# Gated linear attention with both exponentials taken inside 64-token chunks: three sets of products in place of nine

## The diff under test

The levels 0 to 6 become one set of products: `x0` holds q times exp(b - reference) and `x1` holds k times exp(reference - b), where the reference is b at the end of the chunk of 64 tokens before. The levels of 64 and of 128 stay as they were (`x2`, and `x0` again). The attention gets functions of its own, with 5 steps and the 4 of the products with v. The other user of `decay_attention`, layer 3, keeps it.

```diff
+    def gla_attention(self):
+        m, e = self.m, self.e
+        o, Ac = m.l2_ee, m.l2_ac
+        x0, x1, x2 = m.l2_e
+        for n in range(3):
+            self.wait_ge("gla_diff", n)
+            if n == 0:
+                e.activation(x1, x0, ACT.Exp, scale=-1.0).then_inc(*self.up("da_exp", "gla", "k"))
+            x = x2 if n == 1 else x0
+            e.activation(x, x, ACT.Exp).then_inc(*self.up("da_exp", "gla", n))
+            yield
+        yield
+        self.wait_ge("da_mm", "gla", 2, 0)
+        b = self.bank("da_mm", "gla", 2, 0)
+        e.activation(Ac[:, :], b.t, ACT.Copy).then_inc(*self.up("da_cross", "gla", frees=[b]))
+        yield
+        for tt in range(2):
+            for g in range(0, 4, 2):
+                yield
+                self.wait_ge("da_o", "gla", tt, g)
+                b = self.bank("da_o", "gla", tt, g)
+                e.activation(o[:, tt, g * 256:(g + 2) * 256], b.t, ACT.Copy).then_inc(
+                    *self.up("da_out", "gla", tt, g, frees=[b]))
...
-        yield from self.decay_attention("gla", m.l2_ee, 4, 256, m.l2_e, m.l2_ac)
+        yield from self.gla_attention()
...
-            for g in range(0, nh, 2 if tag == "gla" else 4):
-                yield
+            yield
...
+    def gla_attention(self):
+        m, e = self.m, self.e
+        b, At, q, k = m.l2_b[:, :], m.l2_at[:, :], m.l2_q[:, :], m.l2_k[:, :]
+        x0, x1, x2 = m.l2_e
+        chunks = lambda ap: ap.rearrange("p (h c n) -> p h c n", h=4, c=4)
+        pairs = lambda ap, h: ap.rearrange("p (m n) -> p m n", n=2 * h)
+        self.wait_ge("gla", "cum", 3)
+        e.tensor_tensor(chunks(x0)[:, :, 1:4, :], chunks(b)[:, :, 1:4, :], bc(chunks(b)[:, :, 0:3, 63:64], [128, 4, 3, 64]),
+                        SUB)
+        e.tensor_copy(chunks(x0)[:, :, 0, :], chunks(b)[:, :, 0, :]).then_inc(*self.up("gla_diff", 0))
+        B = pairs(b, 64)
+        ref = bc(B[:, :, 63:64], [128, 8, 64])
+        e.tensor_tensor(pairs(x2, 64)[:, :, 0:64], ref, B[:, :, 0:64], SUB)
+        e.tensor_tensor(pairs(x2, 64)[:, :, 64:128], B[:, :, 64:128], ref, SUB).then_inc(*self.up("gla_diff", 1))
+        e.memset(At, 0.0).then_inc(*self.up("da_zero", "gla"))
+        yield
+        self.wait_ge("evicted", "l2_q", 0, 1)
+        self.wait_ge("evicted", "l2_k", 0, 1)
+        self.wait_ge("da_exp", "gla", 0)
+        e.tensor_tensor(x1, x1, k, MUL)
+        e.tensor_tensor(x0, x0, q, MUL).then_inc(*self.up("gla_mul", 0))
+        self.wait_ge("da_exp", "gla", 1)
+        e.tensor_tensor(pairs(x2, 64)[:, :, 0:64], pairs(x2, 64)[:, :, 0:64], pairs(k, 64)[:, :, 0:64], MUL)
+        e.tensor_tensor(pairs(x2, 64)[:, :, 64:128], pairs(x2, 64)[:, :, 64:128], pairs(q, 64)[:, :, 64:128], MUL).then_inc(
+            *self.up("gla_mul", 1))
+        yield
+        for n in range(2):
+            for g in range(2):
+                self.wait_ge("da_mm", "gla", n, 4 * g)
+                if n:
+                    self.wait_ge("da_put", "gla", 0, g)
+                else:
+                    self.wait_ge("da_zero", "gla")
+                bk = self.bank("da_mm", "gla", n, 4 * g)
+                mask = m.lev(6) if n else m.tri
+                e.copy_predicated(At[:, g * 512:(g + 1) * 512].rearrange("p (i t) -> p i t", i=4),
+                                  bc(mask.bitcast(I32).unsqueeze(1), [128, 4, 128]),
+                                  bk.t.rearrange("p (i t) -> p i t", i=4)).then_inc(
+                    *self.up("da_put", "gla", n, g, frees=[bk]))
+            if n == 0:
+                B = pairs(b, 128)
+                ref = bc(B[:, :, 127:128], [128, 4, 128])
+                e.tensor_tensor(pairs(x0, 128)[:, :, 0:128], ref, B[:, :, 0:128], SUB)
+                e.tensor_tensor(pairs(x0, 128)[:, :, 128:256], B[:, :, 128:256], ref, SUB).then_inc(
+                    *self.up("gla_diff", 2))
+            yield
+        self.wait_ge("da_exp", "gla", 2)
+        e.tensor_tensor(pairs(x0, 128)[:, :, 0:128], pairs(x0, 128)[:, :, 0:128], pairs(k, 128)[:, :, 0:128], MUL)
+        e.tensor_tensor(pairs(x0, 128)[:, :, 128:256], pairs(x0, 128)[:, :, 128:256], pairs(q, 128)[:, :, 128:256],
+                        MUL).then_inc(*self.up("gla_mul", 2))
+        yield
+        for i in range(4):
+            yield
...
-        yield from self.decay_attention("gla", m.l2_q[:, :], m.l2_k[:, :], b[:, :], 4, m.l2_e, at, ("gla", "cum", 3),
-                                        ("evicted", "l2_q", 0, 1), ("evicted", "l2_k", 0, 1))
+        yield from self.gla_attention()
...
+    def gla_attention(self):
+        m = self.m
+        At, Ac, v = m.l2_at, m.l2_ac, m.l2_vt
+        x0, x1, x2 = m.l2_e
+        yield
+        for n, (l, r) in enumerate(((x1, x0), (x2, x2), (x0, x0))):
+            yield
+            self.wait_ge("gla_mul", n)
+            for g in range(0, 8 if n < 2 else 4, 4):
+                bk = self.take("ps", "da_mm", "gla", n, g)
+                for i in range(4):
+                    x, y = (g + i, g + i) if n < 2 else (2 * (g + i), 2 * (g + i) + 1)
+                    t = self.mm(bk.t[:, i * 128:(i + 1) * 128], inst(l, x), inst(r, y), start=i == 0)
+                t.then_inc(*self.up("da_mm", "gla", n, g))
+        yield
+        self.wait_ge("da_put", "gla", 1, 1)
+        self.wait_ge("da_cross", "gla")
+        self.wait_ge("evicted", "l2_v", 1, 1)
+        for tt in range(2):
+            for g in range(0, 4, 2):
+                bk = self.take("ps", "da_o", "gla", tt, g)
+                for i in range(2):
+                    hd = g + i
+                    out = bk.t[:, i * 256:(i + 1) * 256]
+                    t = self.mm(out, inst(At, hd * 2 + tt), v[:, tt, hd * 256:(hd + 1) * 256], start=i == 0, stop=tt == 0)
+                    if tt == 1:
+                        t = self.mm(out, inst(Ac, hd), v[:, 0, hd * 256:(hd + 1) * 256], start=False)
+                t.then_inc(*self.up("da_o", "gla", tt, g))
+                yield
...
-        yield from self.decay_attention("gla", m.l2_q, m.l2_k, m.l2_vt, 4, 256, m.l2_e, m.l2_at, m.l2_ac,
-                                        ("evicted", "l2_v", 1, 1), ("evicted", "l2_k", 0, 1), ("gla", "cum", 3))
+        yield from self.gla_attention()
```

## What the kernel has to compute

```python
GLA_HEADS, GLA_DK, GLA_DV, GLA_CHUNK = 4, 128, 256, 64

def gla_chunked(q, k, v, log_a):                  # 256 tokens in 4 chunks of 64
    q = q * (dk ** -0.5)
    b = jnp.cumsum(log_a, axis=3)                 # inside a chunk
    qt = q * jnp.exp(b)
    kt = k * jnp.exp(-b)
    att = jnp.where(causal, jnp.einsum('bhnie,bhnje->bhnij', qt, kt), 0.0)
    o_intra = jnp.einsum('bhnij,bhnjv->bhniv', att, v)
    upd = jnp.einsum('bhnje,bhnjv->bhnev', k * jnp.exp(b_last - b), v)
    ...                                           # state: decayed sum of upd over the chunks
    o_inter = jnp.einsum('bhnie,bhnev->bhniv', qt, s_prev)
    return o_intra + o_inter
```

## The kernel as it stood

| | before |
|---|---|
| median of 3 runs | 3634.02 us |
| the profiled execution's own time | 3634.16 us |
| span of the profiled execution | 3632.3 us |
| mean granted TensorE clock | 0.984 |
| TensorE matmul busy | 3480.5 us (96%) |
| VectorE busy | 1943.6 us (54%) |
| ScalarE busy | 1605.3 us (44%) |
| TensorE on the chain that ended last | 83% |

### Its profile

How to read it: one execution, slowest core, us unless ns; L and a number is a source line. 1 busy time by engine, 2 the same in 40 slices (tenths; PEclk the granted TensorE clock), 3 DMA queues, 4 the chain that set the end, 5 groups by cost and what they waited for, 6 DMA issues and landing times.

```text
span 3632.3 us, 53591 instructions
## 1 busy us (share of the span) xinstructions
PE 3480.5 (96%) x23288; PEld 3204.6 (88%) x23288; DVE 1943.6 (54%) x2476; ACT 1605.3 (44%) x2205; POOL 71.6 (2%) x70
## 2 busy tenths in 40 slices
PE   8999999999899998889999999989999899999998
PEld 8989888878889888679998899879988799989996
DVE  4664554665555647664444444554467544444444
ACT  4564444454543524453444344343455543344443
POOL 0000000000001010000000000000000000000000
PEclk9999999999999999999999999999999999999999
DMA  6455444454442423344555555544433355555554
GB/s 236 157 200 186 151 164 167 161 174 168 147 153 93 151 68 119 128 151 174 185 180 190 186 180 183 184 168 173 167 105 116 140 186 181 179 195 181 182 174 149
DMA packets 83210, 593.31 MB, mean 163 GB/s; under 512 B 9184, under 2 KB 9568, under 8 KB 12192
## 3 DMA queue, kind: packets, MB, share of 16 engines
q1 hardware_dynamic: 80688, 576.23, 45.2%
q0 software_dynamic: 2288, 13.67, 1.0%
HBM read 587.76 MB, written 2.10 MB: 162 GB/s over the span
## 4 chain that ended last, share of the span: by engine, by line
PE 83%; issue 9%; DVE 5%; ACT 2%; POOL 0%; DMA 0%; DVEq 0%; ACTq 0%; POOLq 0%
PE ps L2059 83%; DVE wlo L1248 1%; ACT whi L560 1%; ACT sq L570 0%; DVE l L1394 0%; PE ps L2628 0%; POOL st L449 0%; DVE l L1383 0%; DVE l L1379 0%; DVE l L1378 0%; DVE l L1837 0%; DVE l L1382 0%; DMA xres<-in_x 0%; DVE l L1882 0%; DVE xres L1333 0%
## 5 line engine op out<-in xcount | busy, mean ns | idle before, releaser
L1248 DVE TENSOR_TENSOR wlo<-raw,whi 128x1024 fp32r<-128x1024 f32 x1091 | 1313.8, 1223 | 1271.4 <-ACT whi L560 1269.9
L560 ACT ACTIVATE whi<-raw 128x1024 fp32r<-128x1024 f32 x1091 | 1124.1, 1054 | 948.7 <-PE ps L2059 874.9
L2059 PE MATMUL ps<-xhi,whi 128*128 128x256 f32 (+1 forms) x4976 | 1419.0, 285 | 0.0
L2059 PE MATMUL ps<-xhi,wlo 128*128 128x256 f32 (+1 forms) x4976 | 1409.7, 283 | 0.0
L2059 PE MATMUL ps<-xlo,whi 128*128 128x256 f32 (+1 forms) x4976 | 1409.7, 283 | 0.0
L2059 PEld LDWEIGHTS ps<-xhi,whi 128*128 128x128 f32 (+1 forms) x4976 | 952.5, 191 | 3.2 <-issue 0.7
L2059 PEld LDWEIGHTS ps<-xlo,whi 128*128 128x128 f32 (+1 forms) x4976 | 952.4, 191 | 2.1 <-issue 0.7
L2059 PEld LDWEIGHTS ps<-xhi,wlo 128*128 128x128 f32 (+1 forms) x4976 | 952.0, 191 | 0.7
L2059 PE MATMUL ps<-whi,xhi 128*128 128x512 f32 x1184 | 477.7, 403 | 16.2 <-DVE xlo L1295 7.8
L2059 PE MATMUL ps<-whi,xlo 128*128 128x512 f32 x1184 | 465.0, 393 | 0.0
L2059 PE MATMUL ps<-wlo,xhi 128*128 128x512 f32 x1184 | 464.7, 392 | 0.0
(11 more groups left out here) (320 smaller groups left out, 1832.8 us busy)
## 6 DMA issues: line engine op xcount, KB each, us to landing
raw<-in_ffn_gu SPq DMA_DIRECT2D x176, 1024.0 KB, 5.0
raw<-in_ffn_down SPq DMA_DIRECT2D x88, 1024.0 KB, 5.0
raw<-in_ev_in SPq DMA_DIRECT2D x64, 1024.0 KB, 5.0
raw<-in_ab_in SPq DMA_DIRECT2D x64, 1024.0 KB, 4.9
raw<-in_od_in SPq DMA_DIRECT2D x48, 1024.0 KB, 4.9
raw<-in_nsa_in SPq DMA_DIRECT2D x40, 1024.0 KB, 5.0
raw<-in_ev_out SPq DMA_DIRECT2D x16, 1024.0 KB, 4.9
raw<-in_od_out SPq DMA_DIRECT2D x16, 1024.0 KB, 5.0
```

What stands on the lines that cost most here:

```text
L560: self.e.activation(m.hi[i % NSPLIT][:, 0:w], m.raw[t % NRAW][:, off:off + w], ACT.Copy).then_inc(*self.up("hi", i))
L1248: self.e.tensor_tensor(m.lo[i % NSPLIT][:, 0:w], m.raw[t % NRAW][:, off:off + w], m.hi[i % NSPLIT][:, 0:w].bitcast(F32), SUB).then_inc(*se ...
L2059: return self.e.matmul(out, l, r, start=start, stop=stop, skip_group_check=True)
```

## Forecast, written ahead of the run

The prediction took TensorE to bound the kernel where the change acts. Six sets at 1.8 us save 10.8 us from 3634.0 us, with the pile-up's price unchanged, giving 3623.2 us, range 3619.0 to 3627.0 us.

## On the chip

New time over old: 0.9986, so close to no change.

The kernel after takes 3628.53 us, the median of 20 runs (3623.95 to 3630.37), against 3633.47 us before (20 runs, 3631.23 to 3636.18). The ratio is 0.9986, with a 95% interval of 0.9980 to 0.9993: 4.9 us faster, where 10.8 us were forecast. A second comparison gave 3629.06 us against 3633.88 us, ratio 0.9987 (0.9978 to 0.9996).

The account below looks back on a forecast made before the run.

Parts of the forecast that it names:

- TensorE bounds the attention, so only its products count: Attention: TensorE is busy all 15.00 us of each 15 us window, so the exponentials, products and masked copies removed are off the path.
- Six sets of products go, 1.8 us each, 10.8 us in all: Attention: six sets of 8 products go, each 1.70 us plus 0.1 us for going back, saving 10.8 us.
- No new wait in the attention: Attention: VectorE reaches the pieces for each set's factors before TensorE, and four split pieces stand in reserve, so TensorE never waits.
- The same pile-up of head norm and gating, earlier, at about the same price: Head norm and gating, behind `l2_gc`: their VectorE pile-up comes earlier, still losing some 6 us, 3 us either way.
- How far the start moves: Head norm and gating: generator done seven steps earlier, so they start right behind `l2_gc`'s last block, not some four pieces later.
- The way to the other side: Pile-up meets the `l2_u` evictions badly: second and third gaps, 6 us each, giving 3635 us; slower by over 0.2%: chance 0.03.
- The way the price comes about: Pile-up on VectorE: TensorE idles 2.90 us and 0.86 us, then its clock is at 0.51 for 6 us.
- The range: Whole kernel: 3619.0 to 3627.0 us around 3623.2 us, with the pile-up allowed to move by 3 us either way.

## Looking back

### Why the prediction missed the size

The direction was right, the size was not: 10.8 us were forecast, 4.9 us were measured (ratio 0.9986, interval 0.9980 to 0.9993), and 3628.5 us lies above the range of 3619 to 3627 us. The gain is 0.14%, and a gain of over 0.2% had been given a chance of 0.84.

Set side by side by stretches of the same work, the profiles make the outcome of three parts. The attention is 10.9 us shorter, because TensorE makes 48 small matmuls fewer. The head norm and the gating behind it are 3.0 us longer, because they start earlier. Stages whose code is the same are 3.1 us longer together; they go with a lower clock, and what brings that is open. A piece, below, is one weight piece of 128 x 1024, for which TensorE makes 12 matmuls.

- **TensorE bounds the attention, so only its products count.** Right. It is busy for the whole stretch before (110.55 of 110.55 us) and after (99.66 of 99.66 us), and 19 us less work on VectorE in that stretch (68.46 to 49.52 us) bought nothing there.
- **Six sets of products go, 1.8 us each, 10.8 us in all.** Right. The 33 pieces with the attention took 10.89 us less, in each of two profiles of both kernels. The price was taken from start to start, 1.70 us for 16 records, and not from their busy time of 1.95 us. The Trainium skill says in Trainium Kernel Development and Optimization, section Performance Expectations, that matmul busy time is a bad metric for how close a kernel is to roofline, because matmuls are pipelined. The trace agrees as far as the records overlap here, and the start-to-start distance gave the saving within 0.1 us.
- **No new wait in the attention.** Right: TensorE is busy for all of its 99.66 us.
- **The same pile-up of head norm and gating, earlier, at about the same price.** This is the step that failed. The prediction saw that the generator ends earlier, but priced the pile-up as unchanged, at some 6 us, and left it out of the sum. In the 18 pieces with head norm and gating, which take 48.96 us when nothing waits, TensorE lost 7.5 us before and 10.5 us after, to waits for the lower part of the weights (`wlo`) and to low clock. **That is the main cause of the miss that the runs show: 3.0 us of the gain were given back because the change took seven steps out of the background generator, and the head norm now starts directly behind the eviction of the last gate block.** There ScalarE has just waited 4.33 us for TensorE, and the reserve (from the end of a piece's split to TensorE's start on it) is 4.67 us; before, the products with v stood in between and the reserve at the same piece was 9.97 us. With seven empty steps put back, and the same work as the kernel after, the pile-up cost 7.4 us again and the kernel took 3624.5 us. With four empty steps directly ahead of the head norm it cost 5.2 us and the kernel took 3621.2 us. With one step in two pieces there it cost nothing, and the kernel took 3619.6 us.
- **How far the start moves.** The prediction said some four pieces. The head norm starts in the first piece behind the gate block now and started in the third before. The first piece takes two steps, from a rest carried over at the change of rate, and these are head norm now and were products with v before. The second step takes about 1.3 us of reserve: from the same 4.67 us, 0.48 us are left one piece later, and 1.80 us in the kernel with one step in two pieces, which has no double step. How much of the 3.0 us comes of the reserve at the start and how much of the double step was not tried apart; the empty steps undo both.
- **The way to the other side.** The prediction feared further gaps, at 6 us each, from the evictions of `l2_u`. One such gap opened: TensorE waited 2.98 and 2.88 us where it had waited 0.87 and 2.88 us. The eviction just ahead of the pile-up is that of the last gate block, and not of `l2_u`, and the pile-up rose by 3.0 us and not by 6.
- **The way the price comes about.** The loss is idle time and low clock: two gaps of about 2.9 us, and behind them a clock of 0.67 in the mean of 6 us, the lower of the levels being 1.2 GHz. The Trainium skill describes this pattern in TensorE: Matmul & The Clock Gate, section HAM oscillation — how this bites in real kernels, for a wait for a DMA that returns in a loop: it costs the idle time and then slow matmuls. The traces agree for waits for VectorE, and in the kernel with one step in two pieces neither the gaps nor the low clock are there (48.96 of 48.96 us busy, clock 1.00). But the two parts don't add up freely. In two profiles of the kernel before the pile-up took 56.43 us with 3.8 us of waits at a mean clock of 0.94, and 56.38 us with 4.9 us of waits at 0.97. That fits a stretch whose length is set by when the split pieces are ready, where slow matmuls partly take the place of a wait; it was not tried by itself.
- **The range.** It held the pile-up within 3 us either way, and nothing for the stages with the same code. The stretches that the change touches sum to -7.9 us, about 3626 us, still inside the range. The other 3 us are in stages whose code is the same: 1.0 us ahead of the attention and 1.9 us behind layer 2, in the first pair of profiles. The 1.0 us is no cost of the change, as both lengths occur with the code of either kernel (222.6 to 224.2 us before, 222.5 to 224.2 us after, their variants included). The rest goes with the clock: of the runs with their clock on record, all 48 of the kernel before stand at a mean of 0.984 or 0.985, and 27 of 31 of the kernel after at 0.983. At 0.984 the two are 7.1 us apart (27 runs and three). All three variants fall short in the median as well: the kernel with seven empty steps should gain 10.9 us by its two stretches and gained 8.4 us, the one with four 13.1 and gained 11.7 us, the one with one step in two pieces 18.4 and gained 13.3 us. What lowers the clock in most runs of the kernel after, the shift in time or something else, is open.

### What to carry to other kernels

Work taken out of a background generator that is stepped by the foreground moves everything behind it to another place in the foreground. Before such a change is priced, look at what the next heavy steps will meet there: how far the feeding engines are ahead, and whether one of them has just waited for the bounding engine. And look at the change of rate itself: a rest carried over runs several steps in one piece. With the generator of the kernel before at five steps in nine pieces, seven steps of the head norm and gating fell into one piece, TensorE waited up to 12.1 us, and the kernel took 17.5 us more. Spreading the head norm and the gating of the kernel after over twice the pieces, which also undid its double step, took 10.5 us out of that stretch and 8 to 9 us out of the whole, nearly what taking out 48 matmuls had saved.

### What the runs showed of the hardware

- One kernel's stages with the same code don't take the same time in every execution, and the clock differs with them. The stretch from `w_out` of layer 2 into layer 3 took 276.95 us at a mean clock of 0.98 and 278.86 us at 0.96 in two profiles of the kernel before. The same shows in whole runs: its 27 runs at a mean clock of 0.984 took 3633.3 to 3636.0 us, and its 21 runs at 0.985 took 3631.3 to 3632.9 us. The kernel with one step in two pieces, where TensorE never waits in the pile-up, took 3613.6 us at 0.985, 3617.9 us at 0.984 and 3619.6 to 3620.3 us at 0.983. The Trainium skill says in TensorE: Matmul & The Clock Gate, section What's actually happening, that the number of slow matmuls at a kernel's start varies from run to run of one kernel; in the middle of this one the low clock varies too, by the figures above.
- A gap on TensorE can be dearer than its idle time: the pile-up of the kernel before had 3.8 us of waits and cost 7.5 us. But the low clock is not always a price on top: with 4.9 us of waits and a clock of 0.97 in place of 0.94 the same pile-up cost 7.4 us.
